# Latent queries ahead of latent keys in a two-layer decoder step (RG-LRU, MLA, convolutional FFN)

### What does this kernel compute?

```python
# x: output of layer 0; D = 2048, latent rank 512, 16 heads, 128 + 64 columns a head
def shared_kv(x, pos, kv_in_g, w_dkv, kv_norm_g):
    kv = rms_norm(x, kv_in_g) @ w_dkv                # 2048 x (512 + 64)
    c = rms_norm(kv[..., :KV_LORA], kv_norm_g)
    kr = rope(kv[..., KV_LORA:], pos)
    return c, kr

def mla_query(xn, pos, w_dq, q_g, w_uq, w_uk):
    cq = rms_norm(xn @ w_dq, q_g)                    # 2048 x 512
    q = jnp.einsum('bsl,lhd->bshd', cq, w_uq)        # 512 x 16 x 192
    q_nope, q_rope = q[..., :NOPE_DIM], rope(q[..., NOPE_DIM:], pos)
    q_lat = jnp.einsum('bshd,chd->bshc', q_nope, w_uk)
    return q_lat, q_rope
```

### Which lines change?

The chunk order becomes: latent queries (two pairs at once), first half of the latent keys, rotary key columns, second half of the latent keys. The query norm, with its row sum, root, scaling and split, goes under the second key half; the key norm and the key's rotation are cut into steps (`latent_keys(n)`) behind the copies of the first six query groups. Two row blocks instead of six are turned ahead of the query groups, and the others between them. The rotary weights get a tile of their own (`kr_w`). In the key up-projection both copies of turned weights come ahead of the split of a later chunk, the last two rotations come behind the first copy, and TensorE waits for them two units later. Index changes that only follow from the order are left out.

```diff
-C_DKV = C_FFN0 + FFN_CHUNKS
-C_DQ = C_DKV + 12
-C_UQ = C_DQ + 8
+C_DQ = C_FFN0 + FFN_CHUNKS
+C_DKV = C_DQ + 8
+C_KR = C_DKV + 4
+C_UQ = C_DKV + 12
...
-        MID_BEFORE, MID_STALL = 4, 6
+        MID_STALL = 2
...
# ScalarE
+            split_by_rows(C_DKV + 9, latent_base(C_DKV + 9))
+            act.wait_ge(s.acc_read, 2 * G_DQ + 4)
+            norm(preq, sqs, LT)
+            for c in range(C_DKV + 10, C_DKV + 12):
                 split_by_rows(c, latent_base(c))
-            root(N_C, LORA)
-            for c in range(C_DQ + 8, C_DQ + 12):
+            root(N_CQ, LORA)
+            for c in range(C_UQ, C_UQ + 3):
                 split(c)
+            act.wait_ge(s.c_step, LT)
+            act.activation(cqh[:, :, :], preq[:, :, :], ACT.Copy).then_inc(s.c_hi, 1)
+            split(C_UQ + 3)
...
             for e in range(12):
                 split(C_UQ + 4 + e)
+                if e == 0:
+                    act.wait_ge(s.acc_read, 2 * G_UQ)
+                    norm(pre, sqs, LT)
+                if e == 2:
+                    root(N_C, LORA)
+                if e == 4:
+                    act.wait_ge(s.c_step, 2 * LT)
+                    act.activation(cTh[:, :, :], cT[:, :, :], ACT.Copy).then_inc(s.c_hi, 1)
                 for n in mid_with(e):
                     rows_out(n)
...
             for u in range(8):
-                if u < 4:
-                    split(C_UK + 4 + u)
                 h = 2 * u
                 act.wait_ge(s.uk_turned, h + 1)
...
                 act.activation(ukT[:, h % 8, :], mis[0][:, :], ACT.Copy).then_inc(s.uk_even, 1)
+                if 1 <= u <= 4:
+                    split(C_UK + 3 + u)
...
# VectorE
+            def latent_keys(n):
+
+                if n == 0:
+                    dve.wait_ge(s.sq_done, N_C + 1)
+                    row_sums(sqs[:, :, :])
+                elif n == 1:
+                    dve.tensor_tensor(rot[:, 0, :], prk[:, :], cos_, ALU.mult).then_inc(s.kr_step, 1)
+                    dve.wait_ge(s.kr_rot, 1)
+                    dve.tensor_tensor(krT[:, :], mis[2][:, 0:T], sin_, ALU.mult).then_inc(s.kr_step, 1)
+                    dve.wait_ge(s.kr_step, 2)
+                    dve.tensor_tensor(krT[:, :], krT[:, :], rot[:, 0, :], ALU.add).then_inc(s.kr_step, 1)
+                elif n == 2:
+                    inverse(N_C, rf)
+                    dve.wait_ge(s.tail_saved, 32)
+                    for k in range(LT):
+                        dve.scalar_tensor_tensor(out=cT[:, k, :], in0=pre[:, k, :],
+                                                 scalar=PT[:, PT_KVN + k:PT_KVN + k + 1], in1=rf[:, :],
+                                                 op0=ALU.mult, op1=ALU.mult).then_inc(s.c_step, 1)
+                elif n == 5:
+                    dve.wait_ge(s.c_hi, 2)
+                    dve.tensor_tensor(cTl[:, :, :], cT[:, :, :], cTh[:, :, :].bitcast(F32), ALU.subtract)\
+                        .then_inc(s.c_ready, 1)
...
                         copies(G_UQ + 3 * g4 + e, lambda m: qr[:, 2 * g4 + m, :], c, False)
+                    latent_keys(3 * g4 + e)
...
-            rope(6)
-            rope(7)
             for u in range(8):
-                if u < 4:
-                    split(C_UK + 4 + u)
                 h = 2 * u + 1
...
                 dve.tensor_copy(ukT[:, h % 8, :], mis[1][:, :]).then_inc(s.uk_odd, 1)
+                if u == 0:
+                    rope(6)
+                    rope(7)
+                elif u <= 4:
+                    split(C_UK + 3 + u)
...
# TensorE
-            first_pair(C_DKV, G_DKV, XN_KV)
-            pe.wait_ge(s.acc_read, 2 * G_DKV)
+            first_pair(C_DQ, G_DQ, XN_KV)
+            group(C_DKV, 4, G_DKV, xnh, xnl, xn(XN_KV), free=G_DQ)
+            row_sum(N_X2)
...
-                    last = pe.matmul(acc[0][:, 0:T], hi_whole[:, c % SPLIT, k, 0:P], x[:, 4 * q + k, :],
+                    last = pe.matmul(mis[2][:, 0:T], kr_w[:, q, k, :], x[:, 4 * q + k, :],
...
-            for a in range(2):
-                group(C_DQ + 4 * a, 4, G_DQ + a, xnh, xnl, xn(XN_KV), between=turn_key if a else lambda: row_sum(N_X2),
-                      banks=DQ_BANKS[a], free=(G_DKV, G_DKV + 2)[a])
+            group(C_DKV + 8, 4, G_DKV + 2, xnh, xnl, xn(XN_KV), between=turn_key, early=lambda: row_sum(N_CQ),
+                  free=G_DKV + 1)
...
-            for n in range(MID_BEFORE):
-                turn_out(n)
-            row_sum(N_CQ)
-            for n in range(MID_BEFORE, MID_STALL):
+            for n in range(MID_STALL):
                 turn_out(n)
...
-                    group(C_UQ + 3 * g4 + e, 1, g, cqh, cql, lambda q: pe.wait_ge(s.c_ready, 2),
-                          free=G_UQ if g == G_UQ else None)
+                    group(C_UQ + 3 * g4 + e, 1, g, cqh, cql, lambda q: pe.wait_ge(s.c_ready, 1))
+                    if g4 == 0 and e == 1:
+                        row_sum(N_C)
...
             pe.wait_ge(s.out_rows, len(mid))
+            pe.wait_ge(s.c_ready, 2)
...
-                    pe.wait_ge(s.q_step, 24)
                 elif u >= 2:
+                    if u == 2:
+                        pe.wait_ge(s.q_step, 24)
```

More of the change, by code:

```diff
@@ L69 @@
 G_FFN0 = G_RGO + 8
-G_DKV = G_FFN0 + FFN_PAIRS
-G_DQ = G_DKV + 3
-G_UQ = G_DQ + 2
+G_DQ = G_FFN0 + FFN_PAIRS
+G_DKV = G_DQ + 2
+G_UQ = G_DKV + 3
 G_UK = G_UQ + 12
@@ L114 @@
 SQ_STEPS = 1 + 2 * (KT // 2 - 2)
-N_X0, N_RGO, N_X1, N_F0, N_X2, N_C, N_CQ, N_MO, N_X3, N_F1 = range(10)
+N_X0, N_RGO, N_X1, N_F0, N_X2, N_CQ, N_C, N_MO, N_X3, N_F1 = range(10)
 def parts(c):
-    if C_DKV + 8 <= c < C_DQ:
+    if C_KR <= c < C_KR + 4:
         return 2
@@ L129, in parts_before @@
 def parts_before(c):
-    return sum(parts(d) - 1 for d in range(C_DKV, min(c + 1, C_UK)) if d % RAW == c % RAW)
+    return sum(parts(d) - 1 for d in range(C_DQ, min(c + 1, C_UK)) if d % RAW == c % RAW)
 def loaded(c):
@@ L164, in build @@
         hi = sb("hi", [P, SPLIT, 4, 256], F32R)
-        hi_whole = sb("hi_whole", [P, SPLIT, 4, 256], F32, hi_at)
         lo_at = at[0]
@@ L213, in build @@
         hi_ahead = sb("hi_ahead", [P, AHEAD, 4, 256], F32R, free_at)
+        kr_w = sb("kr_w", [P, 4, 4, P], F32, free_at)
         lo_ahead = sb("lo_ahead", [P, AHEAD, 4, 256], F32R, free_at + 4 * TILE2 + 192)
@@ L284, in build @@
         mis = [ctx.enter_context(nc.psum_tensor(f"mis{n}", [P, 512], F32)) for n in range(4)]
-        DQ_BANKS = ((acc[1], mis[2]), (acc[2], acc[3]))
         pT_ps, o_ps = (mis[2], acc[1]), (acc[3], mis[3])
@@ L568, in _ @@
                 for a in range(2):
-                    chunk(C_DKV + 2 * q + a, rows4(I["w_dkv"], q, 256 * a))
+                    chunk(C_DQ + 2 * q + a, rows4(I["w_dq"][0], q, 256 * a))
+            for q in range(4):
+                chunk(C_DKV + q, rows4(I["w_dkv"], q, 0))
             for q in range(4):
                 for e in range(2):
-                    c = C_DKV + 8 + q
+                    c = C_KR + q
                     chunk(c, rows4(I["w_dkv"], q, LORA, ROPE),
                           raw[:, c % RAW, :, ROPE * e:ROPE * e + ROPE], part=e)
-            for a in range(2):
-                for q in range(4):
-                    chunk(C_DQ + 4 * a + q, rows4(I["w_dq"][0], q, 256 * a))
+            for q in range(4):
+                chunk(C_DKV + 8 + q, rows4(I["w_dkv"], q, 256))
             for g in range(4):
@@ L723, in _ @@
             ffn(0, CS_FFN0, 8)
-            squares(1, G_DKV - KT // 2)
+            squares(1, G_DQ - KT // 2)
             pool.wait_ge(s.chunk_used, C_UQ)
@@ L746, in latent_base @@
         def latent_base(c):
-            if c < C_DKV + 8:
-                return PT_KVIN + 4 * ((c - C_DKV) // 2)
-            return (PT_KVIN if c < C_DQ else PT_NORM + 4 * KT) + 4 * ((c - C_DKV) % 4)
+            if c < C_DKV:
+                return PT_NORM + 4 * KT + 4 * ((c - C_DQ) // 2)
+            return PT_KVIN + 4 * ((c - C_DKV) % 4)
         def split_width(c):
-            return P if C_DKV + 8 <= c < C_DQ else 256
+            return P if C_KR <= c < C_KR + 4 else 256
         def high_at(c, e):
@@ L782, in split_by_rows @@
                 act.wait_ge(s.raw_loaded[c % RAW], loaded(c))
-                if e is None:
-                    act.wait_ge(s.chunk_used, c - SPLIT + 1)
+                whole = C_KR <= c < C_KR + 4
+                if whole:
+                    act.wait_ge(s.chunk_used, C_DQ + 8)
+                elif e is None:
+                    act.wait_ge(s.chunk_used, c - SPLIT - (4 if c >= C_KR + 4 and c < C_UQ else 0) + 1)
                 elif e >= AHEAD:
@@ L787, in split_by_rows @@
                 n = split_width(c)
-                whole = C_DKV + 8 <= c < C_DQ
                 for k in range(4):
-                    dst = hi_whole[:, c % SPLIT, k, 0:n] if whole else high_at(c, e)[:, k, 0:n]
+                    dst = kr_w[:, c - C_KR, k, :] if whole else high_at(c, e)[:, k, 0:n]
                     last = act.activation(dst, raw[:, c % RAW, k, 0:n], ACT.Copy,
@@ L987, in _ @@
```

(94 more changed lines are left out.)

### What did one profiled run look like?

The page is one execution under the profiler, slowest core; times in us unless marked ns, Lnnn a source line. Parts: engine busy times, 40 slices in busy tenths (PEclk is TensorE's granted clock), DMA queues, the critical chain, the costliest instruction groups (busy, mean ns, idle before and its releaser), DMA issues.

```text
span 2551.5 us, 53927 instructions
## 1 busy us (share of the span) xinstructions
PE 2456.7 (96%) x20287; PEld 2384.3 (93%) x20287; DVE 1586.5 (62%) x2707; ACT 1106.9 (43%) x1567; POOL 202.9 (8%) x331
## 2 busy tenths in 40 slices
PE   6999999999999999999888999999999999999998
PEld 5999999999999999999876767999999999999997
DVE  4888568664666556655764446477654666456655
ACT  4378444443344434444542334344343444334434
POOL 1010110000000000002032200210000000000011
PEclk9999999999999999999989999999999999999999
DMA  6554655565556555655443621545655565556552
GB/s 220 165 174 140 198 157 172 168 192 181 179 170 191 180 180 172 190 181 165 122 124 122 220 76 61 181 147 174 188 182 181 170 191 178 184 167 194 176 184 75
DMA packets 428659, 425.80 MB, mean 167 GB/s; under 512 B 29117, under 2 KB 416277, under 8 KB 428265
## 3 DMA queue, kind: packets, MB, share of 16 engines
q1 hardware_dynamic: 422872, 413.53, 51.9%
q0 software_dynamic: 5248, 8.16, 1.0%
q10 hardware_dynamic: 432, 2.66, 0.3%
HBM read 420.86 MB, written 3.95 MB: 166 GB/s over the span
## 4 chain that ended last, share of the span: by engine, by line
PE 86%; DVE 8%; ACT 3%; issue 2%; SPq 0%; DMA 0%; ACTq 0%; DVEq 0%; POOL 0%
PE acc L1805 26%; PE acc L1806 26%; PE acc L1807 26%; DVE lo L1165 2%; PE acc L2123 1%; DVE x L1443 1%; PE mis L2141 1%; PE mis L2219 1%; PE mis L2170 1%; PE mis L2218 1%; ACT hi L778 1%; PE mis L2022 0%; SPq L558 0%; DVE f L1438 0%; DVE lo L1176 0%
## 5 line engine op out<-in xcount | busy, mean ns | idle before, releaser
L1165 DVE TENSOR_TENSOR lo<-raw,hi 128x1024 fp32r<-128x1024 f32 x724 | 874.5, 1225 | 762.4 <-ACT hi L778 761.5
L778 ACT ACTIVATE hi<-raw 128x1024 fp32r<-128x1024 f32 x724 | 756.0, 1057 | 808.4 <-PE acc L1807 801.5
L1805 PE MATMUL acc<-xnh,hi 128*128 128x264 f32 x3552 | 1014.5, 286 | 21.1 <-DVE lo L1165 9.9
L1806 PE MATMUL acc<-xnl,hi 128*128 128x264 f32 x3552 | 1009.9, 284 | 0.0
L1807 PE MATMUL acc<-xnh,lo 128*128 128x264 f32 x3552 | 1009.4, 284 | 0.0
L1805 PEld LDWEIGHTS acc<-xnh,hi 128*128 128x128 f32 x3552 | 671.2, 189 | 22.9 <-issue 18.2
L1806 PEld LDWEIGHTS acc<-xnl,hi 128*128 128x128 f32 x3552 | 671.7, 189 | 0.4
L1807 PEld LDWEIGHTS acc<-xnh,lo 128*128 128x128 f32 x3552 | 669.9, 189 | 0.0
L1805 PE MATMUL acc<-hh,hi 128*128 128x264 f32 x2048 | 582.1, 284 | 0.0
L1806 PE MATMUL acc<-hl,hi 128*128 128x264 f32 x2048 | 581.0, 284 | 0.0
L1807 PE MATMUL acc<-hh,lo 128*128 128x264 f32 x2048 | 581.0, 284 | 0.0
(11 more groups left out here) (345 smaller groups left out, 2105.9 us busy)
## 6 DMA issues: line engine op xcount, KB each, us to landing
raw<-in_w_ffn_g SPq DMA_DIRECT2D x192, 512.0 KB, 4.5
raw<-in_w_ffn_u SPq DMA_DIRECT2D x192, 512.0 KB, 4.1
raw<-in_w_ffn_d SPq DMA_DIRECT2D x192, 512.0 KB, 3.5
raw<-in_w_rg_in SPq DMA_DIRECT2D x64, 512.0 KB, 5.3
raw<-in_w_rg_o SPq DMA_DIRECT2D x32, 512.0 KB, 3.6
raw<-in_w_mla_o SPq DMA_DIRECT2D x32, 512.0 KB, 3.4
cpage_h<-in_cache_kv_latent SPq DMA_DIRECT2D x48, 256.0 KB, 4.9
raw<-in_w_dkv SPq DMA_DIRECT2D x8, 512.0 KB, 3.9
```

The source lines that it names most:

```text
L778: act.activation(high_at(c, e)[:, :, 0:n], raw[:, c % RAW, :, 0:n], ACT.Copy).then_inc(s.hi_ready, 1)
L1165: dve.tensor_tensor(low_at(c, e)[:, :, 0:n], raw[:, c % RAW, :, 0:n], high_at(c, e)[:, :, 0:n].bitcast(F32), ALU.subtract).then_inc(s.lo_r ...
L1805: pe.matmul(out, wh, xh, start=start, stop=False)
L1806: pe.matmul(out, wh, xl, start=False, stop=False)
```

### What were the times without the change?

| | |
|---|---|
| median of 3 runs | 2558.66 us (2558.02 to 2562.35) |
| profiled execution, its own time | 2553.15 us |
| its span | 2551.5 us |
| mean granted TensorE clock | 0.989 |
| TensorE (PE) busy | 2456.7 us, 96% |
| VectorE (DVE) busy | 1586.5 us, 62% |
| ScalarE (ACT) busy | 1106.9 us, 43% |
| chain that ended last | PE 86%, DVE 8%, ACT 3% |

### Did it help?

The edit saved 1.5% of the run time.

The changed kernel takes 2521.56 us (median of 4 runs, 2519.58 to 2521.74) against 2559.71 us for the kernel before; the ratio is 0.9848 with a 95% interval of [0.9831, 0.9865]. Beside the later experiments it took 2520.73 us against 2560.63 us, 0.9857 [0.9834, 0.9879]. The span of the profiled executions went from 2551.5 to 2519.9 us.

The account below looks back on a forecast made before the run. TensorE was taken to bound the kernel, except in short waits for a chain of small steps. Savings of 15.5, 4, 1, 1 and 6 us less 1.8 gave 25.7; less 2.7, 23 us: 2535 us, range 2527 to 2545.

Parts of the forecast that it names:

- the query norm: Before the query up-projection: its norm, scaling and split would be covered by about 30 us of TensorE work.
- the stall at the start of the query up-projection: From 1285 us to the first query group, 16.8 us; one turned output pair and two row sums stay, 15.5 us saved.
- the hole ahead of it: Between 1266 and 1275 us, TensorE busy 4.96 of 9 us; 4 us of idle and about 1 us of clock saved.
- VectorE had room: In the twelve query groups VectorE is busy 27.98 of 47 us, so the key norm fits there.
- four turned outputs: Moved into the query groups at 0.44 us each, costing 1.8 us.
- delays by the key norm: In the query groups: VectorE's key work delays bank copies, 2.7 us given back.
- 1 us of clock: Behind the stall at the query up-projection: TensorE's clock there gives another 1 us.
- TensorE's waits for copies and for the last rotation: Keys' up-projection: 3.9 and 3.1 us for copies of turned weights, 2.3 for the last rotation; 6 of 9.3 us expected back.
- The strongest way to the other side: Query groups: VectorE's long reciprocal and scalings hold back copies and splits, the 23 us return, 2561 us; slower given 0.02.

### Why was the prediction right in its direction and too small?

The prediction said faster, 2535 us, as 23 us off the median before (2558.66 less 23 is 2535.7); measured were 38 to 40 us off, 2521.56 us. The gain has two causes, and each was shown by itself.

The main cause is the new order of the latents. With it alone the kernel took 2536.24 us against 2555.54 us, 19.3 us less. The stage from the last wait for the normed x to the first query group fell from 64.0 to 41.3 us, TensorE's idle time in it from 14.7 us to none, and its granted clock rose from 0.87 to 1.00. The prediction named the query norm as what this order hides, and that is part of it: with the norm's row sum and all that follows it put back behind the second key half the kernel took 2530.47 us, 9.7 us more than the changed kernel beside it. The trace shows 7.2 us of this at that place, with one wait of 5.7 us for the low part of the query latent.

The second cause is the order of copy and split in the keys' up-projection, with the place of the last two rotations. With this part alone the kernel took 2540.45 us, 15.1 us less, and in the traces the stage is 12.3 us shorter.

- **The latents: right in size, too narrow in the cause.** The prediction took 15.5 us for the stall at the start of the query up-projection and 5 us for the hole ahead of it, 20.5 us; the trace gives 22.7. (Its own terms, a turned pair at 0.87 us and two row sums at 0.46, would have left 15.0 of the 16.8 us.) It put the stall down to the query norm. In the trace before, 10.1 of the 16.8 us ran from the norm's squares to the first query group; ahead of them VectorE had three weight splits in front of the key's rotation, and TensorE waited 4.2 us for that. In the hole ahead it waited 4.0 us for a weight split. That these waits went with the new order is read from the two traces; no run divides them from the norm.
- **The query groups: right in that VectorE had room, too careful by 2 us.** The prediction charged 1.8 us for four turned outputs and 2.7 us for delays by the key norm, less 1 us of clock. The stage became 1.4 us longer. VectorE went from 27.98 us busy of 47.3 to 38.75 of 48.7, and TensorE has one wait of 0.4 us there.
- **The keys' up-projection: the step that failed.** The prediction added TensorE's waits for copies and for the last rotation, 9.3 us, said "I expect 6 back" without a reason for the discount, and had no term for what these waits cost TensorE's own work. All came back: idle time in the stage fell from 10.4 to 1.15 us, 9.3 us. Another 3.0 us came from the same 297 matmul records, busy 38.49 us before and 35.45 after. About half of this is the granted clock, which had fallen behind the first waits: 15 matmuls in a row took 0.21 to 0.22 us in place of 0.12, 1.4 us more. The rest is not divided further; part of it is that waits cut the work into pieces (eight transposes in a row take 1.04 to 1.09 us, two pieces of four 0.63 and 0.66). The chain of waits held the reason to count the 9.3 us in full: 1.07 us of ScalarE's split, 1.23 of VectorE's and 0.61 of the copy stood between matmuls and transposes in unit after unit. With the copies alone put behind the splits again the kernel took 2532.61 us, 11 us more than the changed one; with the rotations alone put back the stage was 2.7 us longer. With the whole part undone it took 2536.24 us.
- **The strongest way to the other side did not come.** The prediction's rival was that the key norm stalls the query groups and the 23 us come back there. The key norm's reciprocal and scalings, 3.5 us on VectorE, made TensorE wait nowhere.
- **The base: 5.5 us that no term had.** The sum was taken off the median of 2558.66 us, but its rows are from an execution of 2553.15 us. The kernel before scatters between 2552.7 and 2562.4 us, with granted clocks of 0.989 to 0.984 where they were recorded, the changed kernel by 3 us. Why the kernel before has the lower clock in some executions stays open. It has more holes, but the changed kernel with only the last two rotations put back has just one hole more than the changed kernel, and its runs part into 2519 and 2528 us too.
- **Given back: 3.0 us in attention, by the clock.** The code of sample and prompt attention is the same in all these kernels. That stage ran 3 us longer in the trace after; in a second trace of the changed kernel it did not (175.1 us at a granted clock of 0.97, against 174.8 at 0.97 before and 177.8 at 0.95 in the first). So the 3 us lie within the scatter of one program, and are no price of the change.

In sum: 2.2 us more from the latents, 2.1 less lost in the query groups, 6.3 more in the keys' up-projection, 0.9 at the first cut (scatter ahead of the change), 5.5 from the base, less 3.0 in attention, is 14.0 us; 2535.7 less 2521.56 is 14.1 us. The keys' up-projection is the largest term.

The Trainium skill, "PSUM — Partial Sum Buffer", section "Engine vs sequencer instructions", says that the queues of ScalarE and VectorE are strict first in, first out. This case's traces agree: VectorE's copy of turned weights ran at 1373.43 us, at the end of the split ahead of it, though the transposes had been done since about 1368.

### What carries over to other kernels?

A wait that recurs in every unit of a loop is best sized by following one round through all engines and comparing its length with TensorE's own work in it (here 6.57 us a round against 3.7 to 4.8 once the waits were gone). Where an instruction that waits for this round's matmuls stands ahead of a copy that the next round needs, try them the other way round: here the whole difference came back, and some TensorE time on top. A norm between two projections can be hidden by other matrix work that does not need it; here 8.6 us of steps, from the row sum to the low part of the latent, ran under the second key half and two turned outputs without a wait. A stall named after one chain can hold others: follow it back to its start, step by step. Before a sum is taken off a median, look where the profiled execution lies among the runs.

### What did the runs show of the hardware?

The attention stages hold the same instructions in all these kernels and still took different times. From near the end of the sample attention to the same point of the prompt attention, cut to about a microsecond, in the first trace of the changed kernel and in the second:

```profile
1454.00:1544.00 90.00, 84.16 (x589) 65.30 (x582) 53.45 (x161) 34.68 (x99) 0.00 (x0) 0.91 0.18 57
```

```profile
1458.00:1543.00 85.00, 78.99 (x578) 61.29 (x575) 53.09 (x160) 34.71 (x99) 0.00 (x0) 0.96 0.19 58
```

Between the same two matmuls (the first for the sample attention's last output but one, and the last of the values' up-projection) it is 86.9 and 82.5 us, so two executions of one program differ by 4.4 us there; in the kernel before it is 83.9. TensorE's idle time is the same in these stretches, 5.8 and 6.0 us; its granted clock is not, 0.91 and 0.96. A large part of the difference stands behind a wait of 2.1 us early in the prompt attention, which all three traces have: in 12 us soon after it TensorE was busy throughout, at a mean granted clock of 0.73 in the first trace, 1.00 in the second and 0.86 in the kernel before, so it spent more or less of them at the lower of its two levels (1.2 and 2.4 GHz). A difference of 5 us in this kernel therefore needs several runs or a comparison stage by stage.
